# Seven instead of six feature groups with seven block products in the second layer's w_out

### What is the reference?

```python
D_MODEL, SEQ, DEPTH = 4096, 256, 2

for layer in range(DEPTH):
    h = rms_norm(x, norm_w[layer])
    proj = jnp.einsum('bsd,de->bse', h, w_in[layer])
    ...
    y = jnp.concatenate([y_gla, y_swa, y_diff, y_lru], axis=-1)
    y = y * jax.nn.silu(gate)
    x = x + jnp.einsum('bse,ed->bsd', y, w_out[layer])
```

### Which lines change?

In the second layer, group 6 becomes the seventh fast group. The second layer gets an ORDER of its own, in which group 6 stands at position 14 instead of 0 and the fast positions are 2, 4, ..., 14; the first layer keeps 3, 5, ..., 13. The sums of the seventh group lie where the low-rank weights (wa) were. The activations' splits in the first pair (Y_SPLIT) and the last gating are moved to fit. All functions that used the constants take the layer.

```diff
-    ORDER = (6, 7, 8, 0, 9, 1, 10, 2, 11, 3, 12, 4, 13, 5, 14, 15)
-    FAST = (0, 1, 2, 3, 4, 5)
-    NF = len(FAST)
-    FIRST_FAST, LAST_FAST = 3, 13
-
-
-    Y_SPLIT = {3: 9, 5: 10, 7: 11, 9: 12, 11: 13, 13: 14, 15: 15}
+
+    ORDER = ((6, 7, 8, 0, 9, 1, 10, 2, 11, 3, 12, 4, 13, 5, 14, 15), (7, 8, 0, 9, 1, 10, 2, 11, 3, 12, 4, 13, 5, 14, 6, 15))
+    NF = (6, 7)
+    FAST = tuple(tuple(range(n)) for n in NF)
+    FAST_AT = (tuple(range(3, 14, 2)), tuple(range(2, 15, 2)))
+
+
+    Y_SPLIT = ({3: 9, 5: 10, 7: 11, 9: 12, 11: 13, 13: 14, 15: 15}, {1: 9, 2: 10, 5: 11, 8: 12, 9: 13, 12: 14, 16: 15})
...
-        A_S = nc.alloc_sbuf_tensor_at("sums", [P, NF, 2, 3, P], F32R, offset=YB_AT)
+        A_S = nc.alloc_sbuf_tensor_at("sums", [P, 6, 2, 3, P], F32R, offset=YB_AT)
+        A_S6 = nc.alloc_sbuf_tensor_at("sums6", [P, 2, 3, P], F32R, offset=WA_AT)
+        S6_raw = nc.alloc_sbuf_tensor_at("sums6_raw", [P, 2, 3, P], F32, offset=WA_AT)
...
-        def is_fast(s):
-            return ORDER[s // 2] in FAST
+        def is_fast(layer, s):
+            return s // 2 in FAST_AT[layer]
...
-                        if j == J_OUT - 2 and 5 <= g < 5 + NF:
+                        if j == J_OUT - 2 and 5 <= g < 5 + NF[layer]:
                             sums(layer, g - 5)
...
-                        if c == 0 and s == 4:
+                        if c == 0 and s == (4, 3)[layer]:
                             gate_mult_last(layer)
-                        if c == 0 and s in Y_SPLIT:
-                            split_lo(layer, 1, Y_SPLIT[s])
+                        if c == 0 and s in Y_SPLIT[layer]:
+                            split_lo(layer, 1, Y_SPLIT[layer][s])
...
-                first, last = pos == FIRST_FAST, pos == LAST_FAST
+                first, last = pos == FAST_AT[layer][0], pos == FAST_AT[layer][-1]
```

More of the change, by code:

```diff
@@ L95, in hybrid_trunk @@
         stage = sb("stage", [P, T, NC])
+        WA_AT = -(-nc.sbuf_base // 32) * 32
         wa = sb("wa", [P, KT, AR], F32R)
@@ L162, in hybrid_trunk @@
         x_sq, p_sum = stage[:, 1, :], stage[:, 0, :]
-        A_S = nc.alloc_sbuf_tensor_at("sums", [P, NF, 2, 3, P], F32R, offset=YB_AT)
+        A_S = nc.alloc_sbuf_tensor_at("sums", [P, 6, 2, 3, P], F32R, offset=YB_AT)
+        A_S6 = nc.alloc_sbuf_tensor_at("sums6", [P, 2, 3, P], F32R, offset=WA_AT)
+        S6_raw = nc.alloc_sbuf_tensor_at("sums6_raw", [P, 2, 3, P], F32, offset=WA_AT)
         b_lo = nc.alloc_sbuf_tensor_at("b_lo", [P, 3, NC], F32R, offset=YB_AT + 5120 * 4)
         b_hi = nc.alloc_sbuf_tensor_at("b_hi", [P, 3, NC], F32R, offset=YB_AT + 6656 * 4)
-        S_raw = YB[:, 0:NF * 768].rearrange("p (r q m n) -> p r q m n", r=NF, q=2, m=3)[:, :, 1, :, :]
+        S_raw = YB[:, 0:6 * 768].rearrange("p (r q m n) -> p r q m n", r=6, q=2, m=3)[:, :, 1, :, :]
         b_raw = YB[:, 5120:6656].rearrange("p (m n) -> p m n", m=3)
@@ L239, in pair_group, with sums_of, raw_sums, before @@
             return group(layer, J_OUT + 2 * c, s)
+        def sums_of(r):
+            return A_S[:, r, :, :, :] if r < 6 else A_S6[:, :, :, :]
+        def raw_sums(r):
+            return S_raw[:, r, :, :] if r < 6 else S6_raw[:, 1, :, :]
+        def before(layer):
+            return sum(NF[:layer])
         def fast_number(layer, c, g):
-            return (layer * PAIRS + c) * NF + FAST.index(g)
-        def is_fast(s):
-            return ORDER[s // 2] in FAST
+            return before(layer) * PAIRS + c * NF[layer] + FAST[layer].index(g)
+        def is_fast(layer, s):
+            return s // 2 in FAST_AT[layer]
         def summed(layer, r, step):
-            return layer * 5 * NF + (4 * NF + r + 1 if step == "difference" else 4 * r + step)
+            return before(layer) * 5 + (4 * NF[layer] + r + 1 if step == "difference" else 4 * r + step)
         def sums_split(layer, r):
-            return layer * 2 * NF + r + 1
+            return before(layer) * 2 + r + 1
         def differences_split(layer, r):
-            return layer * 2 * NF + NF + r + 1
+            return before(layer) * 2 + NF[layer] + r + 1
         P_STEPS = 8
         def read_raw(n):
-            s = n % (CHUNKS * NG) - J_OUT * NG
-            return n + 2 if s >= 0 and s % 2 == 0 and is_fast(s % 32) else n + 1
+            layer, s = divmod(n, CHUNKS * NG)
+            s -= J_OUT * NG
+            return n + 2 if s >= 0 and s % 2 == 0 and is_fast(layer, s % 32) else n + 1
         def y_scale(layer, k):
@@ L279, in weights @@
                 else:
-                    rows = slice(ORDER[g // 2] * KG * P, (ORDER[g // 2] + 1) * KG * P)
+                    q = ORDER[layer][g // 2]
+                    rows = slice(q * KG * P, (q + 1) * KG * P)
                     col = (j - J_OUT + g % 2) * NC
@@ L428, in split_hi @@
                     act.wait_ge(x_F, (layer - 1) * 16 + g + 1)
-                    act.wait_ge(w_used, pair_group(layer - 1, PAIRS - 1, 2 * ORDER.index(g) + 1) + 1)
-                    if g in FAST:
+                    act.wait_ge(w_used, pair_group(layer - 1, PAIRS - 1, 2 * ORDER[layer - 1].index(g) + 1) + 1)
+                    if g in FAST[layer - 1]:
                         act.wait_ge(b_used, fast_number(layer - 1, PAIRS - 1, g) + 1)
@@ L587, in hi_out @@
                 act.wait_ge(w_used, n - HI + 1)
-                fast = is_fast(s) and s % 2
+                fast = is_fast(layer, s) and s % 2
                 if fast:
-                    u = fast_number(layer, c, ORDER[s // 2])
+                    u = fast_number(layer, c, ORDER[layer][s // 2])
                     act.wait_ge(b_sum, 3 * u + 1)
@@ L599, in sums_hi @@
                 act.wait_ge(s_sum, summed(layer, r, 4))
-                act.activation(A_S[:, r, 0, :, :], S_raw[:, r, :, :], ACT.Copy).then_inc(s_hi, 1)
+                act.activation(sums_of(r)[:, 0, :, :], raw_sums(r), ACT.Copy).then_inc(s_hi, 1)
             def difference_hi(layer, r):
-                k = KG * FAST[r]
+                k = KG * FAST[layer][r]
                 act.wait_ge(s_sum, summed(layer, r, "difference"))
@@ L769, in _ @@
                             gate_out(layer, j - J_GATE - 1, g)
-                        if j == J_OUT - 2 and 6 <= g < 6 + NF:
+                        if j == J_OUT - 2 and 6 <= g < 6 + NF[layer]:
                             sums_hi(layer, g - 6)
@@ L773, in _ @@
                             split_hi(layer, 1, g - 7)
-                        if j == J_OUT - 1 and 8 <= g < 8 + NF:
+                        if j == J_OUT - 1 and 8 <= g < 8 + NF[layer]:
                             difference_hi(layer, g - 8)
@@ L781, in _ @@
                             project(layer, J_OUT, s)
-                        if c == 0 and s in Y_SPLIT:
-                            split_hi(layer, 1, Y_SPLIT[s])
+                        if c == 0 and s in Y_SPLIT[layer]:
+                            split_hi(layer, 1, Y_SPLIT[layer][s])
                         if c and layer < LAST:
@@ L825, in lo_out @@
                 n = pair_group(layer, c, s)
-                fast = is_fast(s)
-                u = fast_number(layer, c, ORDER[s // 2]) if fast else 0
+                fast = is_fast(layer, s)
+                u = fast_number(layer, c, ORDER[layer][s // 2]) if fast else 0
                 raw = w_raw[:, n % RAW, :, :]
@@ L849, in sums @@
             def sums(layer, r):
-                k = KG * FAST[r]
-                S = S_raw[:, r, :, :]
+                k = KG * FAST[layer][r]
+                S = raw_sums(r)
                 p0, p1 = y_scale(layer, k), y_scale(layer, k + 1)
-                dve.wait_ge(gate_F, layer * 16 + FAST[r] + 1)
+                dve.wait_ge(gate_F, layer * 16 + FAST[layer][r] + 1)
                 dve.tensor_scalar(S[:, 2, :], y_T(k + 1, 1), p1, None, ALU.mult).then_inc(s_sum, 1)
@@ L863, in sums_lo @@
                 dve.wait_ge(s_hi, sums_split(layer, r))
-                dve.tensor_tensor(A_S[:, r, 1, :, :], S_raw[:, r, :, :], A_S[:, r, 0, :, :].bitcast(F32),
+                dve.tensor_tensor(sums_of(r)[:, 1, :, :], raw_sums(r), sums_of(r)[:, 0, :, :].bitcast(F32),
                                   ALU.subtract).then_inc(s_ready, 1)
             def difference(layer, r):
-                k = KG * FAST[r]
-                dve.wait_ge(a_lo, split_at(layer, 1, FAST[r]))
+                k = KG * FAST[layer][r]
+                dve.wait_ge(a_lo, split_at(layer, 1, FAST[layer][r]))
                 dve.tensor_tensor(A_raw[:, k, 1, P:2 * P], y_T(k, 1), y_T(k, 0), ALU.subtract).then_inc(s_sum, 1)
             def difference_lo(layer, r):
-                k = KG * FAST[r]
+                k = KG * FAST[layer][r]
                 dve.wait_ge(s_hi, differences_split(layer, r))
@@ L1317, in _ @@
                                 diff(layer, i * 2 + 2, "sq" if g == 13 else "norm")
-                        if j == J_OUT - 2 and 5 <= g < 5 + NF:
+                        if j == J_OUT - 2 and 5 <= g < 5 + NF[layer]:
                             sums(layer, g - 5)
```

(20 more changed lines are left out.)

### Where does the old version spend its time?

One profiled execution on the slowest core, in us unless ns is written; L12 is line 12 of the kernel. 1 busy time (PEld: TensorE's weight loads), 2 busy tenths in 40 slices (PEclk: granted clock), 3 DMA queues, 4 the chain that ended last, 5 costly groups with the idle time before them and its releaser, 6 DMA issues.

```text
span 2858.9 us, 34803 instructions
## 1 busy us (share of the span) xinstructions
PE 2846.0 (100%) x13219; PEld 2337.2 (82%) x13219; DVE 1841.2 (64%) x2432; ACT 1522.7 (53%) x2141; POOL 54.6 (2%) x85
## 2 busy tenths in 40 slices
PE   9999999999999999999999999999999999999999
PEld 7878888888888888888788788888888888888887
DVE  6545555555666568888864455555556664688888
ACT  6444555555556556555653445555556565564444
POOL 2000000000000000000000000000000000000000
PEclk9999999999999999999999999999999999999999
DMA  8655556666555665666676555566656556656665
GB/s 252 198 170 172 175 179 188 181 187 181 175 169 167 216 191 184 224 216 210 204 218 191 171 176 177 177 187 182 186 173 184 162 173 217 185 190 228 229 221 177
DMA packets 282873, 546.49 MB, mean 191 GB/s; under 512 B 17529, under 2 KB 22273, under 8 KB 282705
## 3 DMA queue, kind: packets, MB, share of 16 engines
q1 hardware_dynamic: 272848, 525.40, 59.6%
q0 software_dynamic: 5168, 16.73, 1.9%
q10 hardware_dynamic: 4688, 2.13, 0.3%
HBM read 535.81 MB, written 8.39 MB: 190 GB/s over the span
## 4 chain that ended last, share of the span: by engine, by line
PE 89%; DVE 4%; DMA 4%; issue 2%; ACT 1%; SPq 0%; DVEq 0%
PE main L1348 76%; PE mixer L1348 11%; DMA w_raw<-in_w_out 3%; DVE w_lo L836 2%; PE mixer L1619 0%; DVE mix_Y L841 0%; ACT b_hi L596 0%; DVE mix_Y L843 0%; DVE b_lo L847 0%; PE mixer L1378 0%; DVE mix L1129 0%; DVE act L799 0%; DVE mix L1116 0%; SPq L285 0%; PE mixer L1555 0%
## 5 line engine op out<-in xcount | busy, mean ns | idle before, releaser
L1348 PE MATMUL main<-w_hi,act 128*128 128x512 f32 x6624 | 2129.7, 394 | 2.3 <-DVE act L808 1.4
L1348 PEld LDWEIGHTS main<-w_hi,act 128*128 128x128 f32 x6624 | 1244.9, 188 | 266.7 <-DVE w_lo L819 6.6
L819 DVE TENSOR_TENSOR w_lo<-w_raw,w_hi 128x1024 fp32r<-128x1024 f32 x736 | 896.9, 1228 | 751.4 <-ACT w_hi L452 747.9
L1348 PE MATMUL main<-w_lo,act 128*128 128x512 f32 x3312 | 1290.9, 390 | 0.0
L452 ACT ACTIVATE w_hi<-w_raw 128x1024 fp32r<-128x1024 f32 x736 | 772.2, 1057 | 645.1 <-PE main L1348 614.8
L1348 PEld LDWEIGHTS main<-w_lo,act 128*128 128x128 f32 x3312 | 623.2, 188 | 122.9
L592 ACT ACTIVATE w_hi<-w_raw 128x1024 fp32r<-128x1024 f32 x256 | 265.3, 1055 | 195.1 <-DMA w_raw<-in_w_out 75.5
L836 DVE TENSOR_TENSOR w_lo<-w_raw,w_hi 128x1024 fp32r<-128x1024 f32 x256 | 307.0, 1220 | 29.3 <-ACT w_hi L592 26.2
L1348 PE MATMUL mixer<-w_hi,act 128*128 128x512 f32 x736 | 240.0, 390 | 0.0
L1348 PEld LDWEIGHTS mixer<-w_hi,act 128*128 128x128 f32 x736 | 138.2, 188 | 29.0 <-issue 0.3
L1348 PE MATMUL mixer<-w_lo,act 128*128 128x512 f32 x368 | 143.2, 389 | 0.0
(11 more groups left out here) (261 smaller groups left out, 1624.8 us busy)
## 6 DMA issues: line engine op xcount, KB each, us to landing
w_raw<-in_w_in SPq DMA_DIRECT2D x736, 512.0 KB, 3.7
w_raw<-in_w_out SPq DMA_DIRECT2D x256, 512.0 KB, 4.4
out<-mix POOLq DMA_DIRECT2D x7, 1024.0 KB, 6.4
mix<-in_x POOLq DMA_DIRECT2D x4, 1024.0 KB, 5.7
mix<-out POOLq DMA_DIRECT2D x4, 1024.0 KB, 7.5
mix_Y<-in_x SPq DMA_DIRECT2D x7, 512.0 KB, 6.7
act_T<-in_lru_w_r ACTq DMA_DIRECT2D x16, 64.0 KB, 2.7
act_T<-in_lru_w_i ACTq DMA_DIRECT2D x16, 64.0 KB, 2.8
```

The costliest lines, as they stand in the source:

```text
L819: dve.tensor_tensor(w_lo[:, n % LO, :, :], w_raw[:, n % RAW, :, :], w_hi[:, n % HI, :, :].bitcast(F32), ALU.subtract).then_inc(w_lo_ready, 1)
L1348: return pe.matmul(out_, lhsT, rhs, start=start, stop=stop, skip_group_check=True)
```

### What were the times without the change?

| | us |
|---|---|
| median of 3 runs (2857.66 to 2858.84) | 2858.33 |
| the profiled execution's own time | 2860.65 |
| its span in the trace | 2858.9 |
| TensorE matmuls busy | 2846.0 |
| TensorE weight loads busy | 2337.2 |
| VectorE busy | 1841.2 |
| ScalarE busy | 1522.7 |

### What was expected?

TensorE was taken to bound the second layer's w_out, with VectorE against the change at pair boundaries. Terms: -2.7 saved, +9 boundaries, +2 first pair, +2.7 end, so 11 us slower: 2869 us, range 2862 to 2877.

### What happened to the run time?

Change in run time: +0.54%.

| | before | after |
|---|---|---|
| median, us | 2858.15 (6 runs, 2857.66 to 2859.8) | 2873.41 (6 runs, 2872.69 to 2873.91) |
| ratio, 95% interval | | 1.0054 [1.0045, 1.0064] |
| span of the profiled execution, us | 2858.9 | 2872.2 |
| VectorE busy, us | 1841.2 | 1860.0 |

The account below looks back on a forecast made before the run.

Parts of the forecast that it names:

- late weights: Second layer's w_out, each pair boundary: 1 to 2 us more lost where weights land late; first fast position already waited 3.99 us.
- The saving, 12 matmuls at 0.227 us, 2.7 us: Second layer's w_out: a seventh fast group drops three matmuls from each of four column pairs, 2.7 us less, 0.1% at best.
- A stop of 1.4 us at each boundary: Boundary of two pairs: TensorE has 27 matmuls left, 6.1 us, against VectorE's 7.5 us, so it stops about 1.4 us.
- 1.7 us in all with the early first fast position: Each boundary, first fast position at 2 instead of 3: VectorE needs 21.4 us, TensorE's 87 matmuls last 19.7; 1.7 us lost.
- 2 us in the first pair: First pair of the second layer's w_out: VectorE also splits activations between its fast positions, put at 2 us lost.
- 2.7 us at the end: Kernel's end: all four additions of the plain products come behind the 6.3 us addition of fast ones, about 2.7 us later.

### Why was the prediction right, and where it was off?

The forecast was 11 us slower (2869 us, 2862 to 2877); measured were 15.3 us (2873.41). The main cause was named: VectorE's addition of the fast products, 6.3 us in one block at the boundary of two column pairs, had two plain positions (10.9 us of matmuls) behind it before and has one now, and TensorE stops until VectorE is through with it and with what the next pair's first matmul needs. With that block shrunk to 1.8 us, by adding 32 of 512 columns, and all else of the change in place, the kernel took 2858.1 us, 15.3 less; with six groups as before but the last fast position at 14, it took 2870.3 us, 13.2 more than before. That the total came within 4.3 us is in part luck: some 4 us of it were forecast as late weights that cost 1.4 us, and a fall of TensorE's clock, which the forecast didn't have, cost some 3 us by estimate (the boundaries with it lost 4.6 and 4.1 us, the one without 2.6, and the first stop was 0.4 us longer). Point by point:

- **The saving, 12 matmuls at 0.227 us, 2.7 us.** The pace held: two neighbouring fast positions are 10.20 us apart before and after. The gain shows nowhere in the time, as the first pair alone takes more than that back.
- **A stop of 1.4 us at each boundary.** Mis-sized: 2.6, 2.2 and 2.2 us, 7.0 in all instead of 4.2. The forecast let TensorE go on with the first weight remainder, 7.5 us after the addition began. It went on 8.2 us after, for its first matmul also needs the plain bank emptied, and that addition (0.69 us) stands behind the remainder on VectorE. The first stop is the longest: there VectorE began the addition without having waited for TensorE, straight after its last weight remainders.
- **1.7 us in all with the early first fast position, and 1 to 2 more for late weights, some 9 us for three boundaries.** This is the step that failed. The loss was 12.7 us and made otherwise. At the first fast position TensorE didn't wait: after the longer stop its summed weights were ready, and its raw weights had landed. After two of the three stops TensorE was granted a clock of 0.57 and 0.67 in the 4 to 5 us that followed, where its 512-column matmuls came up to 0.43 us apart instead of 0.227. Those two boundaries cost 4.6 and 4.1 us, the one that kept its clock 2.6. The late weights were those of the second fast position, by 2.76 and 2.67 us after the first two boundaries, and only after the second boundary did TensorE lose by it, 1.02 us there and 0.33 in the next two intervals.
- **2 us in the first pair.** Half of the size: 4.0 us. The weight remainders and sums come late on VectorE, behind the activations' splits as forecast, but in the two longest intervals of fast positions (11.29 and 11.10 us instead of 10.20) also behind raw weights for which VectorE waited 1.73 and 1.85 us. It belongs to the early start: with six groups at 2, 4, ..., 12 the first pair lost 3.3 us as well, and with six at 4, 6, ..., 14, and the splits moved alike, nothing.
- **2.7 us at the end.** 2.9: 6.5 us from the last matmul to the end of the span, 3.6 before.
- Not forecast: the kernel before lost 1.0 us of its own in its last pair, which is gone.

The sum of the measured parts, -2.7 + 12.7 + 4.0 + 2.9 - 1.0, is 15.9 us.

The early start costs something by itself: six groups from position 2 to 12 took 2865.3 us, 8.2 more than before. The two ends don't add up: 13.2 + 8.2 - 2.7 = 18.7, against 15.3, or 16.3 above the 2857.1 us that the kernel before took beside these runs; and 2.2 of the 8.2 us weren't located. A likely reason is that each stop of TensorE lets VectorE and the weights catch up, so that less comes late afterwards; the third boundary, where nothing came late, fits that, but no run isolated it.

### What carries over to other kernels?

When a schedule gains a few matmuls by filling the last free slots, look at what those slots were covering: here two plain positions at the end of a pair hid a 6.3 us block of another engine, and taking one of them alone cost about five times what the seventh group saved (13.2 us against 2.7). Follow a boundary through to the first matmul behind it with every semaphore that matmul waits for, the drained accumulator as well as the operand. And where TensorE runs without a gap, price a new stop at more than its length, as the matmuls after it may come at the lower clock: here that was worth about 1.5 us for a stop of 2.2 us, in the boundary that lost 4.1 us against the one that lost 2.6.

### What did the runs show of the hardware?

- Stops of 2.2 to 2.6 us in an otherwise unbroken stream of matmuls were followed by a lower granted clock in four of six cases (means of 0.57 and 0.67 over 4 to 5 us in the kernel after, 0.64 and 0.65 in the one with six groups ending at position 14, against 1.00). The matmuls then came about 0.43 us apart, at the lower of the clock's two levels (1.2 GHz against 2.4). With the addition thinned there was neither a stop nor a lower clock at the boundaries. In each of the two kernels a stop of 2.22 us was followed by a lower clock at one boundary and not at another, which shows that the length of the stop alone doesn't decide it; what does stayed open.
- The Trainium skill ("TensorE: Matmul & The Clock Gate", section "Wait — 56ns, not 53.3ns?") gives 426.7 ns from start to start for 512 columns at the lower clock and 215.7 ns at the full one. The 0.43 us of the trace agrees with the first; at the full clock this kernel's matmuls of split float32 operands come every 0.227 us, 5% further apart than the second, and the measured pace is what the sums here go by.
- A VectorE addition of 128x32 took 0.19 us where one of 128x512 took 0.69: a sixteenth of the columns for over a quarter of the time.
